# Modulation values of a two-block network on one Trainium2 core: weights laid out one column per partition, and one opening stage in place of two

## The chip, the cores and the metric

The kernel runs on one core of one Trainium2 chip. The metric is device time in microseconds (us) of one execution, lower is better; the median of three runs is quoted.

## The reference, cut to what matters

A network of two transformer-like blocks over 512 tokens of 1024 channels, all in f32. Every norm in it is modulated by values that depend on a condition vector alone:

```python
c_act = silu(c)                                # [1, 1024]
mod = c_act @ ada_w[l] + ada_b[l]              # [1, 6 * 1024], for each of two layers
sh1, sc1, g1, sh2, sc2, g2 = split(mod, 6)
hn = rms_norm(h, g) * (1 + sc1) + sh1
proj = hn @ w_in                               # [512, 1024] @ [1024, 4096]: q, f, i, g
```

Two more such products follow, one with `kv_ada_w` (2 x 1024 columns, the same condition) and one with `w_ada_2` (3 x 1024 columns, a second condition `silu(c_2)`). Together that is 17 x 1024 = 17408 columns of 1024 weights, 71 MB of f32 that are read once and used for a single row. After the projection come a gated linear recurrence (HGRN), attention, two expert layers with gathered weights and a second block; the change doesn't touch those.

## The kernel before, in words

**The modulation values.** `mod` is a tile of 128 x 136: value j of a group of 128 lies in partition j. The weights come in 136 loads of 512 KB, called modulation slabs here (tile `vring`, five slots, `NVRING = 5`; loaded by `load_vslab`, L190, from GpSimd's queue). One slab holds 512 output columns for two of the eight groups of 128 input rows: partition p has input row p of each. VectorE multiplies each row by the condition of that partition and adds it to an accumulator of 128 x 512 (`psums`, two of them): one `tensor_scalar` for the first of eight rows (L300, L488), then seven `scalar_tensor_tensor` (L304, L491), two instructions per slab. After four slabs TensorE sums the accumulator over the partitions: four matmuls of 128 columns against a vector of ones (L247, L451; in f32 each leaves two records), which put the values into PSUM bank 7. A last VectorE instruction adds the bias (L497, L2933).

**The opening.** `first_loads` (L2870) loads the vectors, the constants, an integer mask and the tokens `h` from SP's queue, starts the first five modulation slabs, and computes silu of the conditions and a softmax for the recurrence. It ends when all four loads of SP have landed. Then `first_mods` (L410) takes the first 16 modulation slabs (the shift and scale of the first norm). Beside them ScalarE squares the tokens, takes the root and scales; VectorE's part of the root waits behind slab 7. TensorE transposes the tokens (L443) while the last sums run. SP starts the first three weight slabs of the projection (`load_slab`, L165, 2 MB each, three slots) when four modulation slabs are left. With the values known, VectorE and ScalarE write `xT` (L504, L473).

**The projection.** `project` (L195) runs twice, as `in_a` for the first 256 tokens and as `in_b` for the others. Each has eight weight slabs with four jobs each (eight matmuls of 256 columns, L264, taken out of PSUM by ScalarE, L344 and L350). `in_a` takes 56 more modulation slabs on VectorE and `in_b` the last 64. In `vector_parts` (L287) VectorE may run ahead up to a count set by the job (`vectors_by`, L207); since ScalarE takes all jobs out, in `in_a` VectorE never waits for a job. TensorE does the sums of finished groups between jobs (`vector_sums`, L241). GpSimd issues the next load of a slot when its slab is used (L236). SP loads weight slab i + 3 when the jobs of slab i are out. A stage ends when the jobs and all its modulation slabs are done. Beside `in_b` runs the first half of the recurrence (`hgrn_half`), one step per job on TensorE, ScalarE and VectorE: VectorE prepares `reach` tiles (L660 to L665) and TensorE's next step (L583) waits for them.

[...]

Of the kernel before, what the change touches and what calls it, by code (L numbers as in the profile page):

```python
# [30 lines left out]
VCOLS = 512  # L31
VK = 2
NVRING = 5
NPART = 2
# [66 lines left out]
def vector_plan():  # L101

    wide = [("ada_w", 0, 6), ("ada_w", 1, 6), ("kv_ada_w", None, 2), ("w_ada_2", 0, 3)]
    return [(name, layer, c, k) for name, layer, n in wide for c in range(0, n * D, VCOLS) for k in range(0, ND, VK)]

# [6 lines left out]
def build(nc, io, out, ctx):  # L112
# [75 lines left out]
    v_loaded = sems(ctx, *[f"v_loaded{i}" for i in range(NVRING)])  # L188

    def load_vslab(eng, i):  # L190
        if i < len(vslabs):
            eng.dma_start(vring[:, i % NVRING].rearrange("p k n -> p (k n)"), io["vslabs"][i]).then_inc(v_loaded[i % NVRING], 16)  # L192


    def project(name, slab_jobs, vectors=(), after=None, beside=None, banks=range(6)):  # L195
# [9 lines left out]
        NBANK, PIECES = len(banks), ND // VK  # L205
# [5 lines left out]
        with ExitStack() as st:  # L211
            filled, vector_done, part_sum, act_out, dve_out, dve_step, act_step = sems(
                st, *[name + x for x in ("_filled", "_vector", "_part_sum", "_act_out", "_dve_out", "_dve_step", "_act_step")])
            psums = sbuf(st, name + "_psums", [P, NPART, VCOLS]) if nv else None
            taken = {"act": act_out, "dve": dve_out}
            with nc.Block(no_gpsimd_drain=True) as block:
                @block.sync
                def _(sp):
                    for i, _ in slab_jobs:


                        n = last_job[i]
                        sp.wait_ge(filled, n + 1)
                        sp.wait_ge(taken[jobs[n][1][1]], order[jobs[n][1][1]].index(n) + 1)
                        load_slab(sp, i + NRING)
                    if nv and not jobs:

                        sp.wait_ge(part_sum, VK * (nv - 4))
                        for i in range(NRING):
                            load_slab(sp, i)  # L230

                @block.gpsimd
                def _(pool):
                    for m in range(nv):

                        pool.wait_ge(part_sum, VK * (m + 1))  # L236
                        load_vslab(pool, v0 + m + NVRING)

                @block.tensor
                def _(pe):  # L240
                    def vector_sums(a, b):  # L241
                        for m in range(a, b):

                            pe.wait_ge(part_sum, ND * (m + 1))
                            for j in range(VCOLS // P):
                                col = (VCOLS // P) * (v0 // PIECES + m) + j
                                mm = nc.tensor.matmul(ps[:, 7, col:col + 1], psums[:, m % NPART, P * j:P * j + P],  # L247
                                                      ones[:, 0:1], start=True, stop=True)
                            mm.then_inc(vector_done, 1)

                    seen, done = None, 0
                    for n, (i, (mms, eng, evac)) in enumerate(jobs):
# [31 lines left out]
                def _(dve):  # L284
                    step = Chain(dve, dve_step)

                    def vector_parts(a, b):  # L287
                        for m in range(a, b):
                            i = v0 + m
                            cond = v("c_2" if vslabs[i][0] == "w_ada_2" else "c")  # L290
                            dve.wait_ge(v_loaded[i % NVRING], 16 * (i // NVRING + 1))
                            group, k0 = m // PIECES, VK * (m % PIECES)
                            if k0 == 0 and group >= NPART:

                                dve.wait_ge(vector_done, group - NPART + 1)
                            acc = psums[:, group % NPART, :]
                            for k in range(k0, k0 + VK):
                                one, part = cond[:, k:k + 1], vring[:, i % NVRING, k - k0, :]
                                if k == 0:
                                    ins = nc.vector.tensor_scalar(acc, part, one, None, ALU.mult)  # L300
                                else:

                                    dve.wait_ge(part_sum, ND * group + k)
                                    ins = nc.vector.scalar_tensor_tensor(acc, part, one, acc, ALU.mult, ALU.add)  # L304
                                ins.then_inc(part_sum, 1)
# [16 lines left out]
                    if nv:  # L322
                        dve.wait_ge(vector_done, nv // PIECES)
# [86 lines left out]
    def first_mods(nv, xn):  # L410
# [3 lines left out]
        PIECES = ND // VK  # L414
        scale, shift = mod[:, 8:16], mod[:, 0:8]
        with ExitStack() as st:
            psums = sbuf(st, "fm_psums", [P, NPART, VCOLS])
# [3 lines left out]
            (part_sum, vector_done, squared, root_in, root_mid, root_out, scaled, turned, mods_taken, norm_ready, dve_s) = sems(  # L421
                st, *["fm_" + x for x in ("part_sum", "vector", "squared", "root_in", "root_mid", "root_out", "scaled", "turned",
                                          "mods_taken", "norm_ready", "dve")])
            with nc.Block(no_gpsimd_drain=True) as block:  # L424
                @block.sync
                def _(sp):
                    sp.wait_ge(part_sum, VK * (nv - 4))
                    for i in range(NRING):
                        load_slab(sp, i)

                @block.gpsimd
                def _(pool):
                    for m in range(nv):
                        pool.wait_ge(part_sum, VK * (m + 1))
                        load_vslab(pool, m + NVRING)

                @block.tensor
                def _(pe):
# [7 lines left out]
                    groups = nv // PIECES  # L446
                    for m in range(groups):
                        pe.wait_ge(part_sum, ND * (m + 1))
                        for j in range(VCOLS // P):
                            col = (VCOLS // P) * m + j  # L450
                            mm = nc.tensor.matmul(ps[:, 7, col:col + 1], psums[:, m % NPART, P * j:P * j + P], ones[:, 0:1],  # L451
                                                  start=True, stop=True)
                        mm.then_inc(vector_done, 1)
                        if m == groups - 2:
                            for k in range(ND - 1):
                                turn(k)
                    pe.wait_ge(mods_taken, 1)
                    turn(ND - 1)

                @block.scalar  # L460
                def _(act):
                    for t in range(NT):
# [5 lines left out]
                    for t in range(NT):  # L468
                        nc.scalar.activation(xn[:, t, :], h[:, t, :], ACT.Copy, scale=ss[:, t:t + 1]).then_inc(scaled, 1)
                    act.wait_ge(norm_ready, 1)  # L470
# [5 lines left out]
                def _(dve):  # L476
                    step = Chain(dve, dve_s)
                    ve = nc.vector
                    for m in range(nv):
                        group, k0 = m // PIECES, VK * (m % PIECES)  # L480
                        dve.wait_ge(v_loaded[m % NVRING], 16 * (m // NVRING + 1))
                        if k0 == 0 and group >= NPART:
                            dve.wait_ge(vector_done, group - NPART + 1)
                        acc = psums[:, group % NPART, :]
                        for k in range(k0, k0 + VK):
                            one, part = v("c")[:, k:k + 1], vring[:, m % NVRING, k - k0, :]
                            if k == 0:
                                ins = ve.tensor_scalar(acc, part, one, None, ALU.mult)  # L488
                            else:
                                dve.wait_ge(part_sum, ND * group + k)  # L490
                                ins = ve.scalar_tensor_tensor(acc, part, one, acc, ALU.mult, ALU.add)  # L491
                            ins.then_inc(part_sum, 1)
                        if m == 7:
                            dve.wait_ge(squared, NT)
                            ve.tensor_scalar(ss[:], ss[:], 1.0 / D, EPS, ALU.mult, ALU.add).then_inc(root_in, 1)
                    dve.wait_ge(vector_done, nv // PIECES)
                    ve.tensor_tensor(mod[:, 0:16], ps[:, 7, 0:16], v("bias", 0, 16), ALU.add).then_inc(mods_taken, 1)  # L497
# [2372 lines left out]
    def first_loads():  # L2870

        with ExitStack() as st:
            e = sbuf(st, "pre_e", [P, 2, 16])
            m = sbuf(st, "pre_m", [P, H])
            loaded, h_loaded, shifted, powers, dve_s, act_s = sems(
                st, "loaded", "h_loaded", "shifted", "powers", "pre_dve", "pre_act")
            with nc.Block(no_gpsimd_drain=True) as block:
                @block.sync
                def _(sp):
                    sp.dma_start(vec[:], io["vec"]).then_inc(loaded, 16)  # L2880
                    sp.dma_start(const[:], io["const"]).then_inc(loaded, 16)
                    sp.dma_start(imask[:], io["imask"]).then_inc(loaded, 16)
# [215 lines left out]
```

## Time and profile before

| | |
|---|---|
| median of three runs | 2353.26 us (2348.24 to 2353.56) |
| the profiled execution | 2344.32 us, its span 2342.6 us |
| TensorE busy over the span | 82% |
| VectorE, ScalarE, GpSimd busy | 68%, 34%, 28% |
| memory traffic | 319 GB/s mean |
| opening until the projection starts | 0 to 48.1 us |
| `in_a`, `in_b` | 48.1 to 177.9 us, 177.9 to 357.5 us |

Busy shares are means over stages with different limits. The change lies wholly in the first 357.5 us, so the page is of use only as a frame; what follows is read from windows, from the timeline and from the waits of that stretch. PE is TensorE, PEld its weight loads, DVE VectorE, ACT ScalarE, POOL GpSimd; SPq and POOLq are the queues that issue transfers.

### The profile page before, as it was taken

To read this page: it belongs to the slowest core of one execution; us is meant where nothing else is said; L and a number is where in the kernel's file an instruction comes from. 1 tells how busy PE (TensorE), PEld (TensorE's weight loads), DVE (VectorE), ACT (ScalarE), POOL (GpSimd) and SP (SyncE) were. 2 spreads that over 40 slices of the span, in tenths; PEclk is the share of its full clock that TensorE was granted. 3 is DMA by queue.
4 is the path that set the end of the run, shared out by engine and by line. 5 is a ranking of instruction groups with operands and counts; after the bars stand their busy time and mean duration, and the time that the engine had idled before them with its cause. 6 is when DMAs were issued, how large, how long until landed. Compare 5 with 4: busy or idle time off the path is not lost. (4 is left out here: it accounts for less than half of the span.)

```text
span 2342.6 us, 32611 instructions
## 1 busy us (share of the span) xinstructions
PE 1932.3 (82%) x12376; PEld 1255.9 (54%) x12376; DVE 1598.1 (68%) x3594; ACT 801.3 (34%) x1826; POOL 662.3 (28%) x657
## 2 busy tenths in 40 slices
PE   3999997689786679888869998895887885999797
PEld 3887886565242136545526655651443442767664
DVE  5668876577968676655667798767797544368853
ACT  3112222133442342454343366334323224233222
POOL 2222110034344433344332345333344441000000
PEclk9998998899797679999989999897898996899899
DMA  8998772179999999999999999999899994222200
GB/s 330 375 372 307 255 273 109 45 304 418 392 415 421 421 415 419 419 415 419 419 414 361 409 368 419 417 408 403 341 419 411 419 419 201 99 78 82 99 11 27
DMA packets 124685, 746.57 MB, mean 319 GB/s; under 512 B 13536, under 2 KB 16608, under 8 KB 56304
## 3 DMA queue, kind: packets, MB, share of 16 engines
q0 software_dynamic: 93792, 610.66, 64.4%
q1 hardware_dynamic: 30736, 133.82, 14.8%
q8 instruction: 98, 1.61, 0.3%
q14 instruction: 59, 0.48, 0.1%
HBM read 741.02 MB, written 3.41 MB: 318 GB/s over the span
## 5 line engine op out<-in xcount | busy, mean ns | idle before, releaser
L1970 DVE CUSTOM_DVE_ANT_0 got<-got,xk 128x1024 f32<-128x1024 f32 x512 | 621.9, 1224 | 339.4 <-DMA got<-in_peer_uv,idx 335.3
L1873 POOL DMA_INDIRECT got<-in_peer_uv,idx x512 | 587.0, 1147 | 890.8 <-PE ps L1835 802.2
L1835 PE MATMUL ps<-got,diag 64*64 64x512 f32 x3936 | 581.7, 684 | 188.2 <-ACT diag L1930 131.9
L1925 ACT ACTIVATE gelu<-eye,hid 128x64 f32<-128x64 f32 x492 | 170.5, 347 | 767.2 <-DVE hid L1970 766.1
L1835 PEld LDWEIGHTS ps<-got,diag 64*64 64x64 f32 x3936 | 121.5, 144 | 446.0 <-ACT diag L1930 278.3
L1342 PE MATMUL ps<-xT,ring 128*128 128x256 f32 x928 | 233.2, 399 | 0.0
L1342 PEld LDWEIGHTS ps<-xT,ring 128*128 128x128 f32 x928 | 173.4, 195 | 74.3 <-issue 51.3
L1028 PE MATMUL ps<-xT,ring 128*128 128x256 f32 x768 | 185.2, 389 | 6.2 <-ACT xT L1143 3.5
L1930 ACT ACTIVATE diag<-gelu,gate 128x64 f32<-128x64 f32 x492 | 171.1, 348 | 46.1 <-ACT gelu L1925 1.1
L1028 PEld LDWEIGHTS ps<-xT,ring 128*128 128x128 f32 x768 | 140.2, 190 | 82.0 <-issue 56.8
L192 POOL DMA_DIRECT2D vring<-in_vslabs x136 | 72.5, 534 | 272.4 <-DVE in_b_psums L304 137.6
L1057 PEld LDWEIGHTS ps<-ring,xT 128*128 128x128 f32 x1024 | 118.2, 192 | 43.0 <-issue 38.2
L1057 PE MATMUL ps<-ring,xT 128*128 128x128 f32 x1024 | 128.1, 280 | 0.8 <-ACT xT L1176 0.8
L264 PE MATMUL ps<-xT,ring 128*128 128x256 f32 x512 | 122.2, 399 | 3.9 <-PEq L424 3.1
L264 PE MATMUL ps<-ring,xT 128*128 128x256 f32 x512 | 117.5, 387 | 0.0
L264 PEld LDWEIGHTS ps<-xT,ring 128*128 128x128 f32 x512 | 101.1, 201 | 18.6 <-issue 4.2
L264 PEld LDWEIGHTS ps<-ring,xT 128*128 128x128 f32 x512 | 97.3, 193 | 12.8
L304 DVE SCALAR_TENSOR_TENSOR in_a_psums<-vring,vec,in_a_psums 128x512 f32<-128x512 f32 x98 | 73.7, 752 | 36.7 <-DMA vring<-in_vslabs 31.5
L304 DVE SCALAR_TENSOR_TENSOR in_b_psums<-vring,vec,in_b_psums 128x512 f32<-128x512 f32 x112 | 84.1, 751 | 6.7 <-DVE in_b_psums L304 0.5
L1801 PEld LDWEIGHTS ps<-xT,ring 128*128 128x128 f32 x512 | 61.5, 198 | 23.2 <-issue 20.7
L1801 PE MATMUL ps<-xT,ring 128*128 128x128 f32 x512 | 66.5, 286 | 2.7 <-PEq L133 2.7
L781 PEld LDWEIGHTS ps<-ring,xT 128*128 128x128 f32 x512 | 60.6, 195 | 12.3 <-issue 11.4
(629 smaller groups left out, 2424.7 us busy)
## 6 DMA issues: line engine op xcount, KB each, us to landing
ring<-in_small SPq DMA_DIRECT2D x158, 512.0 KB, 7.9
vring<-in_vslabs POOLq DMA_DIRECT2D x136, 512.0 KB, 6.9
ring<-in_slabs SPq DMA_DIRECT2D x18, 2048.0 KB, 10.4
got<-in_peer_uv,idx POOLq DMA_INDIRECT x512, 13.4
h<-in_x SPq DMA_DIRECT2D x2, 2048.0 KB, 7.8
w_out<-in_slabs SPq DMA_DIRECT2D x2, 2048.0 KB, 10.2
out<-h SPq DMA_DIRECT2D x4, 512.0 KB, 2.6
bias_rows<-brow POOLq DMA_DIRECT2D x1, 1280.0 KB, 4.7
```

The lines of the kernel that those rows point to most:

```text
L192: eng.dma_start(vring[:, i % NVRING].rearrange("p k n -> p (k n)"), io["vslabs"][i]).then_inc(v_loaded[i % NVRING], 16)
L264: mm = nc.tensor.matmul(o, l, r, start=start, stop=end)
L304: ins = nc.vector.scalar_tensor_tensor(acc, part, one, acc, ALU.mult, ALU.add)
L1028: mm = nc.tensor.matmul(bank[:, 0:2 * P], w[:, k, :], xT[:, k, own], start=(k == 0), stop=(k == ND - 1))
L1057: mm = nc.tensor.matmul(bank[:, P * half:P * half + P], x[:, k, P * half:P * half + P], w[:, k, :], start=(k == 0), stop=(k == ND - 1))
L1342: mm = nc.tensor.matmul(bank[:, 0:2 * P], w[:, k, :], xT[:, k, own], start=(k == 0), stop=(k == ND - 1))
L1801: mm = nc.tensor.matmul(ps[:, bank, P * half:P * half + P], slab(Q0_SLABS[g])[:, k, c:c + P], xT[:, k, P * w:P * w + P], start=(k == 0), s ...
L1835: mm = nc.tensor.matmul(ps[to:to + HALF, i, :], diag[own, d % NDIAG, :], got[own, n % GRING, 1, 512 * g:512 * g + 512], start=(k == 0), st ...
L1873: nc.gpsimd.indirect_dma_start(out=got[:, n % GRING].rearrange("p a d -> p (a d)"), out_offset=None, in_=table, in_offset=bass.IndirectOff ...
L1925: nc.scalar.activation(gelu_of[:, n % 2, :], eye2[:], ACT.Gelu, scale=hid[:, w % 2, k:k + 1]).then_inc(gelu_done, 1)
L1930: nc.scalar.activation(diag[:, i, :], gelu_of[:, n % 2, :], ACT.Copy, scale=gate[:, w % 2, k:k + 1]).then_inc(diag_ready, 1)
L1970: nc.vector.tensor_tensor_reduce(row_in, row_in, xk[:, w % 2, :], 1.0, 0.0, ALU.mult, ALU.add, hid[:, w % 2, k:k + 1]).then_inc(dotted, 1)
```

## The change

- The weights are laid out anew on the host: a modulation slab is now one group of 128 output columns, one column per partition, with all 1024 input rows along the free axis. There are 136 slabs of 512 KB as before, one for each column of `mod`.
- The condition is needed as a row that is the same in every partition (`crow`, 128 x 2 x 1024). VectorE multiplies the identity by the condition, TensorE multiplies that by ones (`to_rows`), ScalarE copies it out (`take_row`). The second condition's row is made later in the same stage, from eight small ScalarE copies.
- One `tensor_tensor_reduce` of 128 x 1024 per slab multiplies by that row and accumulates the whole value into `mod`. The accumulators `psums`, the seven chained additions and TensorE's sums are gone.
- `first_loads` is merged into `first_mods`, with a wait for each load of its own; `h` is issued ahead of the mask. The ring has four slots instead of five, but the first twelve slabs are issued at once, eight of them into tiles that are free until the projection (`f_all`, `v_all`).
- The root's VectorE part now waits behind slab 3; SP starts the weight slabs when 11 of 16 slabs are used.

```diff
-NVRING = 5
+NVRING = 4
+NFIRST = 16
+AHEAD = 3 * NVRING
...
+    def vector_home(i):
+        if i >= AHEAD or i < NVRING:
+            return vring[:, i % NVRING, :]
+        if i < 2 * NVRING:
+            return f_all[:].rearrange("p h t -> p (h t)")[:, D * (i - NVRING):D * (i - NVRING + 1)]
+        return v_all[:, i - 2 * NVRING, :]
...
+    def vector_dot(i):
+        part = vector_home(i)
+        return nc.vector.tensor_tensor_reduce(part, part, crow[:, 1 if vslabs[i][0] == "w_ada_2" else 0, :], 1.0, 0.0, ALU.mult, ALU.add,
+                                              mod[:, i:i + 1])
...
                 def _(pool):
                     for m in range(nv):
-                        pool.wait_ge(part_sum, VK * (m + 1))
+                        pool.wait_ge(vector_done, m + 1)
                         load_vslab(pool, v0 + m + NVRING)
...
-                        if nv and n >= 2:
-                            vector_sums(done, vectors_by(n - 2) // PIECES)
-                            done = vectors_by(n - 2) // PIECES
-                    vector_sums(done, nv // PIECES)
...
-    def first_mods(nv, xn):
+    def first_mods(nv, xn, spread):
...
                 def _(sp):
-                    sp.wait_ge(part_sum, VK * (nv - 4))
+                    sp.dma_start(vec[:], io["vec"]).then_inc(vec_loaded, 16)
+                    sp.dma_start(const[:], io["const"]).then_inc(const_loaded, 16)
+                    sp.dma_start(h[:], io["x"][0].rearrange("(t p) d -> p t d", p=P)).then_inc(h_loaded, 16)
+                    sp.dma_start(imask[:], io["imask"]).then_inc(imask_loaded, 16)
+                    sp.wait_ge(vector_done, nv - 5)
                     for i in range(NRING):
                         load_slab(sp, i)
+                    sp.wait_ge(imask_loaded, 16)
...
+                    def to_rows(i):
+                        for g in range(2):
+                            mm = nc.tensor.matmul(ps[:, 6 + g, :], ones, spread[:, 4 * g:4 * g + 4, P * i:P * i + P], start=True, stop=True)
+                        mm.then_inc(summed, 1)
...
+                    pe.wait_ge(spread_c, 1)
+                    to_rows(0)
+                    for k in range(ND - 2):
+                        turn(k)
+                    pe.wait_ge(row_out, 1)
+                    pe.wait_ge(spread_c2, 1)
+                    to_rows(1)
+                    pe.wait_ge(row_out, 2)
+                    for k in range(ND - 2, ND):
+                        turn(k)
...
+                    take_row(0)
+                    act.wait_ge(h_loaded, 16)
                     for t in range(NT):
...
+                    for k in range(ND):
+                        ins = nc.scalar.activation(spread[:, k, P:2 * P], ident, ACT.Copy, scale=v("c_2")[:, k:k + 1])
+                    ins.then_inc(spread_c2, 1)
+                    take_row(1)
...
+                    for i in range(nv):
+                        wait_vslab(dve, i)
+                        vector_dot(i).then_inc(vector_done, 1)
+                        if i == 3:
                             dve.wait_ge(squared, NT)
                             ve.tensor_scalar(ss[:], ss[:], 1.0 / D, EPS, ALU.mult, ALU.add).then_inc(root_in, 1)
...
-    def first_loads():
...
-            first_loads()
...
-    arrays["vslabs"] = np.stack([by_partition(name, layer, [(c, VCOLS)], VCOLS)[:, VCOLS * k:VCOLS * (k + VK)]
-                                 for name, layer, c, k in vector_plan()])
+    arrays["vslabs"] = np.stack([np.ascontiguousarray((a[name] if layer is None else a[name][layer])[:, c:c + P].T)
+                                 for name, layer, c in vector_plan()])
```

## Rows read from the trace of the kernel before

**Rows 1.** Windows: the three stages and one stretch; (x) counts, PEclk the granted clock.
```profile
core 0: us, PE busy (x) PEld busy (x) DVE busy (x) ACT busy (x) POOL busy (x), PEclk, DMA share, GB/s
0.00:48.00 48.00, 12.69 (x64) 12.20 (x64) 27.84 (x49) 16.35 (x23) 11.48 (x25) 0.98 0.85 310
48.00:178.00 130.00, 126.32 (x625) 112.29 (x625) 79.90 (x114) 16.14 (x35) 29.71 (x56) 0.97 0.97 378
178.00:357.50 179.50, 164.68 (x992) 146.41 (x992) 143.25 (x267) 44.37 (x64) 31.52 (x59) 0.94 0.73 268
40.00:60.00 20.00, 16.66 (x74) 14.55 (x73) 8.17 (x15) 4.84 (x7) 2.12 (x4) 0.83 0.99 413
```

**Rows 2.** Timeline, opening stage: start, us, engine, line, operation, idle before, releaser.
```profile
6.75 0.17 DVE L2904 TENSOR_TENSOR pre_m<-vec 128x8 f32<-128x8 f32 x1 [6.75 <-DMA imask<-in_imask]
...
17.22 1.06 ACT L465 ACTIVATE rows<-h 128x1024 f32<-128x1024 f32 x1 [9.85 <-PEq L2877]
...
21.73 0.19 ACT L465 ACTIVATION_READ_ACCUMULATOR rows<-h 128x1 f32 x1
...
35.68 0.48 DVE L488 TENSOR_SCALAR fm_psums<-vring,vec 128x512 f32<-128x512 f32 x1
35.79 29.63 SPq L168 DMA_DIRECT2D ring<-in_slabs  x4
...
36.19 5.68 DVE L491 SCALAR_TENSOR_TENSOR fm_psums<-vring,vec,fm_psums 128x512 f32<-128x512 f32 x7
...
44.16 0.17 DVE L497 TENSOR_TENSOR mod<-ps,vec 128x16 f32<-128x16 f32 x1 [2.29 <-PE ps L451]
...
48.12 16.46 PE L264 MATMUL ps<-xT,ring 128*128 128x256 f32 x64 [3.08 <-PEq L424]
```

**Rows 3.** Line 1970, product with accumulation: ns least/median/most, first and last start, form.
```profile
L1970 DVE CUSTOM_DVE_ANT_0 got<-got,xk x512: 1210/1225/1294, 488.4 to 1960.5; 128x1024 f32<-128x1024 f32 x171
L1970 DVE DVE_READ_ACCUMULATOR2_ANT hid<- x512: 75/82/89, 489.5 to 1961.7; 128x1 f32 x171
```

**Rows 4.** Line 762, TensorE's broadcast of a row, the same columns.
```profile
L762 PE MATMUL ps<-fr_spread,const x4: 1061/1061/1222, 369.0 to 371.7; 128*128 128x512 f32 x4
```

**Rows 5.** Waits, first 380 us: waiter, releaser, us in total, times, longest.
```profile
DVE in_a_psums L304 <- DMA vring<-in_vslabs: 31.5, 11, 5.5
```

**Rows 6.** Timeline, end of the first projection and start of the second.
```profile
165.12 0.38 ACT L350 ACTIVATE g_all<-ps 128x256 f32<-128x256 f32 x1 [3.96 <-PE ps L264]
...
172.03 0.38 ACT L350 ACTIVATE g_all<-ps 128x256 f32<-128x256 f32 x1 [3.07 <-PE ps L264]
...
175.49 1.55 PE L247 MATMUL ps<-const,in_a_psums 128*128 128x1 f32 x8 [2.72 <-DVE in_a_psums L304]
...
177.88 16.43 PE L264 MATMUL ps<-xT,ring 128*128 128x256 f32 x64 [0.84 <-PEq L216]
```

**Rows 7.** DMA issues, 50 to 178 us: KB each, median us to landing.
```profile
vring<-in_vslabs POOLq DMA_DIRECT2D x56, 512.0 KB, 9.5
ring<-in_slabs SPq DMA_DIRECT2D x8, 2048.0 KB, 10.5
```

**Rows 8.** Line 192, loads of modulation weights, the whole run.
```profile
DMA to landing us min/median/max: 3.5/6.9/20.9
```

**Rows 9.** Timeline, second projection and its end.
```profile
206.12 0.56 PE L583 MATMUL ps<-h,hg_reach 128*16 128x16 f32 x16 [4.00 <-DVE hg_reach L665]
...
309.23 1.03 PE L247 MATMUL ps<-const,in_b_psums 128*128 128x1 f32 x8
...
356.74 0.23 DVE L2933 TENSOR_TENSOR mod<-ps,vec 128x64 f32<-128x64 f32 x1 [1.96 <-PE ps L247]
```

**Rows 10.** Windows, instructions on the tile vring alone: DVE busy (x), POOL busy (x).
```profile
177.80:206.00 28.20, 14.23 (x20) 4.78 (x9) 0.91 0.77 300
262.60:275.20 12.60, 5.83 (x9) 1.59 (x3) 0.99 0.79 289
333.00:355.00 22.00, 14.48 (x20) 2.65 (x5) 0.96 0.60 216
```

More of the change, by code:

```diff
@@ L103, in vector_plan @@
     wide = [("ada_w", 0, 6), ("ada_w", 1, 6), ("kv_ada_w", None, 2), ("w_ada_2", 0, 3)]
-    return [(name, layer, c, k) for name, layer, n in wide for c in range(0, n * D, VCOLS) for k in range(0, ND, VK)]
+    return [(name, layer, c) for name, layer, n in wide for c in range(0, n * D, P)]
 def program(nc, io, out):
@@ L240, in _ @@
                 def _(pe):
[L241 to L251, printed above, removed]
+                    seen = None
                     for n, (i, (mms, eng, evac)) in enumerate(jobs):
@@ L289, in vector_parts @@
                             i = v0 + m
[L290 to L305, printed above, removed]
+                            wait_vslab(dve, i)
+                            vector_dot(i).then_inc(vector_done, 1)
                     done = outs = 0
@@ L478, in _ @@
                     ve = nc.vector
[L479 to L493, printed above, removed]
+                    dve.wait_ge(vec_loaded, 16)
@@ new lines, in _ @@
+                    step(ve.tensor_tensor(v("c", 0, 16), v("c", 0, 16), e[:, 0, :], ALU.mult))
+                    dve.wait_ge(const_loaded, 16)
+                    ve.tensor_tensor(spread[:, :, 0:P], ident.unsqueeze(1).broadcast_to([P, ND, P]),
+                                     v("c").unsqueeze(2).broadcast_to([P, ND, P]), ALU.mult).then_inc(spread_c, 1)
+                    dve.wait_ge(powers, 2)
+                    step(ve.tensor_tensor(m[:], e[:, 1, 0:H], e[:, 1, H:2 * H], ALU.add))
@@ L2927, in build @@
         with ExitStack() as st_v:
-            vring = sbuf(st_v, "vring", [P, NVRING, VK, VCOLS])
-            first_loads()
+            vring = sbuf(st_v, "vring", [P, NVRING, D])
+            crow = sbuf(st_v, "crow", [P, 2, D])
             def take_mods(a, b):
                 def after(step):
-                    step(nc.vector.tensor_tensor(mod[:, a:b], ps[:, 7, a:b], v("bias", a, b - a), ALU.add))
+                    step(nc.vector.tensor_tensor(mod[:, a:b], mod[:, a:b], v("bias", a, b - a), ALU.add))
                 return after
-            pieces = ND // VK
-            first = 2 * D // VCOLS * pieces
-            middle = first + 14 * pieces
-            first_mods(first, g_all)
+            first, middle = NFIRST, NFIRST + 56
+            first_mods(first, g_all, q_all)
             def half_jobs(p):
@@ L2958, in half_jobs @@
                 return jobs
-            project("in_a", half_jobs(0), range(first, middle), take_mods(16, 16 + 4 * 14))
+            project("in_a", half_jobs(0), range(first, middle), take_mods(first, middle))
             with ExitStack() as st_a:
@@ L2970, in build @@
                     beside[e] = paced(side[e], lag)
-                project("in_b", half_jobs(1), range(middle, len(vslabs)), take_mods(16 + 4 * 14, NMOD), beside=beside,
+                project("in_b", half_jobs(1), range(middle, len(vslabs)), take_mods(middle, NMOD), beside=beside,
                         banks=(4, 5, 6))
```

127 lines of the change are left out of this document (50 added, 77 removed).

## The prediction

> **What bounds the kernel now.** The change ends with the second projection, so I read the windows of the three stages first [rows 1], then, stage by stage, what ends last. Nothing behind 357.5 us is touched: what the stages gain, the span gains.
>
> The opening lasts 48.1 us, and VectorE sets its length from 17 us on: four modulation slabs take from 35.68 to 41.87 us, 1.55 us each [rows 2], with hardly a gap. Then the last sums, the bias and `xT` follow, and the projection starts at 48.12.
>
> In `in_a` two things run close together. TensorE shows 126 of 130 us busy, and the transfers are in use for 97% of the time at 378 GB/s [rows 1]. TensorE's pace can be read from ScalarE: a job comes out every 3.45 us (3.07 idle and 0.38 busy), and every 4.34 us where a group of sums lies between [rows 6], so a group costs TensorE 0.89 us. The last job is out at 172.4. But the stage goes on: TensorE waits 2.72 us for VectorE before the last sums [rows 6], and VectorE waited for slabs for 31.5 us in this stage in one group of instructions alone [rows 5]. So the transfers end `in_a`, TensorE being 3 us behind them.
>
> In `in_b` the transfers have room (share 0.73) and TensorE is busy for 165 of 179.5 us [rows 1]. It stops where the recurrence has TensorE wait for VectorE, as at 206.12 (4.00 us) [rows 9], and at the end, where VectorE works off its last slabs and the bias waits 1.96 us for the sums.
>
> **The price of one slab.** Each slab loses two instructions, 1.55 us, and gains one. The kernel has the same form in its expert layers: 1.225 us, with a read of the accumulator of 0.082 us [rows 3]. If the read overlaps the next start the slab costs 1.225 us, if not 1.307; I take 1.27, so a slab saves 0.28 us. All 136 save 38 us of VectorE, of which only what lies on a path counts.
>
> **The opening.** Merged, the stage has no barrier, but VectorE stands behind slab 3 until all four squares are done. Before, the squares began at 17.22 and the last was read at 21.92, 4.7 us [rows 2]. The same 2 MB of `h` come with less ahead on SP's queue (the mask now follows) and with more beside them (twelve modulation slabs instead of five), so I leave the time: squares done at 21.9, the root's input at 22.1. The four slabs ahead of that must be done by then. Condition and constants are there by 6.75 us, when VectorE now begins [rows 2]; silu takes about 1 us, the product with the identity one pass of 1024, 1.22 us like [rows 3], TensorE four records of 1.061 [rows 4], ScalarE's copy about 1.06 like its squares: `crow` is there at some 14.5 us and four slabs are done at 19.6. This chain of some 8 us costs nothing as long as `h` covers it; were `h` early, it would count. Then twelve slabs, 12 x 1.27 = 15.2, end at 37.3. From the bias on all is as before: 48.12 - 44.16 = 3.96. The projection starts at **41.3** instead of 48.1: **-6.8**. ScalarE's eight small copies, the second broadcast and the last transposes lie beside these twelve slabs, and cost nothing unless they end after 37.3. Bounds: `h` 2 us earlier gives -8.8, 3 us later -3.8.
>
> The first weight slab must be there at 41.3. SP issues it after 11 slabs, 22.1 + 7 x 1.27 = 31.0 us, instead of 35.79 [rows 2]; at the median of 10.5 us [rows 7] it lands at 41.5. No cover is left here, and no wait of size either.
>
> **`in_a`.** TensorE: four jobs in 16.46 us as now [rows 2], then 28 x 3.45 = 96.6, so its work ends at 41.3 + 113.1 = 154.4; 13 groups of sums at 0.89 are gone. Transfers: from 31.0 us on, ten weight slabs of 2.097 MB and the 56 modulation slabs of this stage must come, 50.3 MB. Before, from 35.8 to 175.5, ten weight slabs and 60 modulation slabs came, 52.4 MB at 375 GB/s. The rate after is bounded by that from below and from above by 413 GB/s, which 40 to 60 us show [rows 1]. In between, I take the dips for VectorE's: 0.524 MB in 1.55 us are 338 GB/s while no weight slab is on its way, and 0.524 in 1.27 would be 413; but the ring has one slot less, and with a share of 0.97 the transfers had little left. I take 390, nearer to the lower end: 129 us, so the last slab is used at 160.0. Before, the second projection started 2.39 us after VectorE's last slab, and 1.55 of that was a group of sums [rows 6]; now 0.84, so it starts at **160.8** instead of 177.88, **-17.1**, of which 10.3 are this stage's. Bounds: at 375 GB/s 165.9 (-12.0); at 413 TensorE ends last, 155.6 with the way out (-22.3).
>
> One page of the Trainium skill speaks against this. "DMA: Bandwidth & Descriptors", section "Where 436 GB/s comes from", says that for loads from memory the memory's side, some 358 GB/s per core, is the limit and not the fabric's 435. By it the 50.3 MB would take 141 us and `in_b` start at 172; the trace has 413 GB/s over 20 us [rows 1] and speaks against it.
>
> **`in_b`.** Ahead of the first `reach` tiles VectorE works off ten slabs (20 records) [rows 10] while TensorE waits 4.00 us for it [rows 9]: -2.8. Ahead of the second such wait there are four whole slabs (9 records in that window) [rows 10]: -1.1. Between, eight groups of sums at 0.89 lie on TensorE's path (in the second projection one of 1.03 is shown as an example [rows 9]): -7.1; the two right after a wait run at about 1.55 [rows 6]: -3.1. At the end VectorE's last ten slabs [rows 10] save 2.8 and the wait of 1.96 for the sums is gone [rows 9]. Together -18.9. What is late next: two jobs will take some 9.8 us, and VectorE needs a slab every 2.45 us. With four slots a load then has 9.8 us, where the median under the heavier traffic of `in_a` was 9.5 [rows 7]; some waits may come, and I take **-18**. Bounds: only the VectorE parts and the end, -10.5 less such waits, so -9; all of it with slabs at 1.225, -20.
>
> **The sum.** -6.8 - 10.3 - 18 = -35. The profiled execution took 2344.32 us (span 2342.6); the median of the runs lies 0.4% above it. From the median, 2353.3 - 35 = **2318 us**. The bounds together give -21 to -42.
>
> **The rivals.**
> (1) The transfers hold `in_a` as they do now, at 375 GB/s or below. For it: the share of 0.97 and the lost slot. Against: the dips at VectorE's pace. At 375 the sum is -12 - 18 = -30, 2323; at 5% less, 356 GB/s, the 50.3 MB take 141 us, `in_b` starts at 173, and the sum is -5 - 18 = -23, 2330. Chance 0.22. (The Trainium skill's limit, named above, would put it at the lower of these rates.)
> (2) TensorE ends `in_a`, and nothing waits in `in_b`: -22.3 - 20 = -42, 2311. For it: 413 GB/s in the trace. Against: no 100 us of this stage showed it. Chance 0.10.
> (3) The change doesn't give what it says for a slab: the product with accumulation and its waits come to 1.55 us again. The opening gains 12 x 0.28 less (-3.4), `in_a` starts later by as much but still ends with the transfers (about -15), `in_b` keeps only the sums (-12): -27, 2326. [Rows 3] speak against it. Chance 0.05.
> (4) Slower: the four slots starve `in_b`. VectorE takes its slabs in order and prepares `reach` behind them, so a late slab stops TensorE. Seven weight slabs come in this stage. If beside each of them a load took the 20.9 us that the slowest one took [rows 8], VectorE would stand 20.9 - 9.8 = 11 us each time, 78 us in all: 2353 - 35 + 78 = 2396. It decides from 35/7 = 5 us each, a landing over 14.8 us. Against: the median of 9.5 at a share of 0.97. Chance 0.03; no change at all gets the same.
>
> **How the numbers follow.** The forecast has 0.57. The range takes in the bounds of -21 and -42, (1) to (3) and some 5 us of spread between runs: 2304 to 2337. A measurement of this kernel can tell about 0.3%, 7 us, from no change. All cases but (4) and "no change" gain over 20 us: faster 0.94, same 0.03, slower 0.03.
>
> **What would show it.** In the changed profile: the products at 1.2 to 1.3 us in line with `vring`; the first job of the projection near 41 us, with VectorE's wait for the squares behind slab 3; jobs every 3.45 us throughout `in_a`, VectorE waiting for DMA and the stage ending near 160; in `in_b` no records of 128x1 on TensorE, shorter waits for `hg_reach`, and the stage ending near 322. I am wrong if the first weight slab is late, if VectorE waits for DMA in `in_b`, or if a product takes 1.5 us or more.

## The result, and the profile after

The changed kernel takes **2337.39 us** (median of four runs, 2333.31 to 2345.64) against 2353.41 us of the kernel before (four runs, 2348.24 to 2356.46): ratio 0.9941, 95% interval 0.9916 to 0.9966. It is faster by 16 us, 0.7%. I had forecast 2318, a gain of 35, with a range of 2304 to 2337. The direction was right, the gain less than half of the forecast.

The stages say where the gain is missing (us; the forecast is the prediction's, the others are read from the timelines of two profiled executions of each kernel):

| | before | before, repeated | forecast | after | after, repeated |
|---|---|---|---|---|---|
| projection starts | 48.12 | 47.11 | 41.3 | 39.36 | 37.52 |
| `in_b` starts | 177.88 | 177.94 | 160.8 | 181.56 | 180.71 |
| bias at the end of `in_b` | 356.74 | 358.12 | about 322 | 350.24 | 345.85 |

The opening gains 8.8 us, more than forecast. `in_a` then **loses** 12.5 us (142.2 instead of 129.8), all of the opening's gain and more. `in_b` gains 10.2 instead of 18. By these two profiled executions 6.5 us are left, by the repeated ones 12.3. Behind `in_b` nothing was changed, and the rest of the span, from the last bias on, takes between 1985.9 and 1995.9 us in the four executions, in no order of kernels. So two single times can't be compared below some 10 us; the medians can, and the stages, which repeat within 1 to 3.5 us.

The windows of the changed kernel answer to [rows 1]. The third row is the stretch of `in_a` in which all jobs are done, the last two are parts of it:

```profile
core 0: us, PE busy (x) PEld busy (x) DVE busy (x) ACT busy (x) POOL busy (x), PEclk, DMA share, GB/s
0.00:39.30 39.30, 13.11 (x40) 7.84 (x40) 24.94 (x50) 20.62 (x33) 10.88 (x24) 0.74 0.95 372
39.30:150.50 111.20, 110.75 (x512) 97.20 (x512) 49.89 (x81) 16.11 (x35) 21.05 (x40) 1.00 0.93 360
150.50:181.50 31.00, 0.00 (x0) 0.00 (x0) 19.25 (x33) 0.02 (x1) 8.52 (x17) 0.54 0.90 332
181.50:351.00 169.50, 149.55 (x864) 130.13 (x864) 128.46 (x267) 44.37 (x64) 31.83 (x61) 0.92 0.77 278
...
160.00:170.00 10.00, 0.00 (x0) 0.00 (x0) 7.39 (x12) 0.00 (x0) 2.99 (x6) 0.50 0.87 302
170.00:180.00 10.00, 0.00 (x0) 0.00 (x0) 6.70 (x11) 0.00 (x0) 2.81 (x6) 0.50 0.89 316
```

TensorE is at work without a gap until 150.5 us and then does nothing for 31. VectorE isn't the bound either: 69 of 142 us busy. The traffic in this stage **fell**, from 378 GB/s [rows 1] to 354: 360 while TensorE had jobs, 332 after.

The opening, timeline of the changed kernel (start, us, engine, line, operation, idle before and releaser), to be held against [rows 2]:

```profile
16.36 1.06 ACT L478 ACTIVATE rows<-h 128x1024 f32<-128x1024 f32 x1 [5.73 <-DMA h<-in_x]
...
21.08 0.17 DVE L522 TENSOR_SCALAR fm_ss<-fm_ss 128x4 f32<-128x4 f32 x1 [3.66 <-ACT rows L478]
21.16 1.22 DVE L211 CUSTOM_DVE_ANT_0 f_all<-f_all,crow 128x1024 f32<-128x1024 f32 x1
22.30 0.08 DVE L211 DVE_READ_ACCUMULATOR2_ANT mod<- 128x1 f32 x1
22.30 1.22 DVE L211 CUSTOM_DVE_ANT_0 f_all<-f_all,crow 128x1024 f32<-128x1024 f32 x1
...
35.02 0.18 DVE L524 TENSOR_TENSOR mod<-mod,vec 128x16 f32<-128x16 f32 x1
35.31 1.02 ACT L466 ACTIVATE crow<-ps 128x1024 f32<-128x1024 f32 x1 [4.59 <-PE ps L447]
...
36.23 2.78 ACT L491 ACTIVATE xT<-ps,mod,fm_norm_a 128x512 f32<-128x512 f32 x4
...
39.36 5.85 PE L268 MATMUL ps<-xT,ring 128*128 128x256 f32 x26 [1.88 <-PEq L413]
```

The squares are the cover that the prediction named: VectorE waits 3.66 us for them behind slab 3. From there on a product starts every 1.14 us, the read of the accumulator and even the tail of the product lying beside the next one. By kind of instruction, line 211 (ns least/median/most, first and last start) answers to [rows 3]:

```profile
L211 DVE DVE_READ_ACCUMULATOR2_ANT mod<- x136: 80/83/86, 11.9 to 350.1; 128x1 f32 x136
L211 DVE CUSTOM_DVE_ANT_0 vring<-vring,crow x128: 1215/1225/1228, 10.8 to 349.0; 128x1024 f32<-128x1024 f32 x128
```

The end of `in_a`, the same kernel's timeline; compare [rows 6]:

```profile
136.78 14.14 SPq L167 DMA_DIRECT2D ring<-in_slabs  x2
136.84 0.53 POOL L200 DMA_DIRECT2D vring<-in_vslabs  x1 [0.72 <-DVE mod L211]
...
140.21 1.23 DVE L211 CUSTOM_DVE_ANT_0 vring<-vring,crow 128x1024 f32<-128x1024 f32 x1 [0.99 <-DMA vring<-in_vslabs]
...
141.74 0.53 POOL L200 DMA_DIRECT2D vring<-in_vslabs  x1 [1.70 <-DVE mod L211]
...
146.69 0.38 ACT L336 ACTIVATE g_all<-ps 128x256 f32<-128x256 f32 x1 [3.07 <-PE ps L268]
...
148.54 1.23 DVE L211 CUSTOM_DVE_ANT_0 vring<-vring,crow 128x1024 f32<-128x1024 f32 x1 [7.09 <-DMA vring<-in_vslabs]
...
150.14 0.38 ACT L336 ACTIVATE g_all<-ps 128x256 f32<-128x256 f32 x1 [3.07 <-PE ps L268]
...
180.74 0.22 DVE L2909 TENSOR_TENSOR mod<-mod,vec 128x56 f32<-128x56 f32 x1
...
181.56 23.84 PE L268 MATMUL ps<-xT,ring 128*128 128x256 f32 x96 [31.46 <-PEq L235]
```

At 136.78 SP issues a weight slab. The modulation slab issued beside it, at 136.84, is used at 148.54, 11.7 us later. In between VectorE used what had been on its way, at 141.74 all four slots were loading, and GpSimd could issue nothing more. A weight slab isn't even needed for that: the last of this stretch was issued at 150.59 and landed 9.5 us later, and from 160 to 180 us, with modulation slabs alone, the traffic was lowest, 302 and 316 GB/s (last two windows above).

VectorE's waits for slabs in `in_a` (waiter, releaser, us in total, times, longest): the kernel before, in a second group of instructions that belongs to [rows 5], and the changed kernel:

```profile
DVE in_a_psums L300 <- DMA vring<-in_vslabs: 11.0, 3, 5.6
```
```profile
DVE vring L211 <- DMA vring<-in_vslabs: 72.3, 28, 7.2
```

With the 31.5 us of [rows 5], 42.5 us in 14 waits became 72.3 us in 28.

### The profile page after: what moved, and what is told of

Its sections match the earlier page's. It is cut to its first block and busy times, and to the rows that moved or that the text cites. A ratio compares the mean times of both kernels' runs of the same rounds, so it can differ in the third digit from the quotient of the medians.

```text
span 2343.9 us, 31974 instructions
## 1 busy us (share of the span) xinstructions
PE 1904.0 (81%) x12112; PEld 1219.7 (52%) x12112; DVE 1571.3 (67%) x3595; ACT 804.9 (34%) x1836; POOL 666.5 (28%) x657
## 5 line engine op out<-in xcount | busy, mean ns | idle before, releaser
L1369 PE MATMUL ps<-xT,ring 128*128 128x256 f32 x928 | 231.7, 397 | 0.0
L211 DVE CUSTOM_DVE_ANT_0 vring<-vring,crow 128x1024 f32<-128x1024 f32 x128 | 154.4, 1224 | 111.4 <-DMA vring<-in_vslabs 104.5
L1055 PE MATMUL ps<-xT,ring 128*128 128x256 f32 x768 | 185.3, 389 | 4.0 <-ACT xT L1181 2.5
L268 PE MATMUL ps<-xT,ring 128*128 128x256 f32 x512 | 117.5, 391 | 33.3 <-PEq L235 31.5
L1084 PE MATMUL ps<-ring,xT 128*128 128x128 f32 x1024 | 128.1, 280 | 0.8 <-ACT xT L1203 0.8
L268 PEld LDWEIGHTS ps<-ring,xT 128*128 128x128 f32 x512 | 99.1, 195 | 13.9
L808 PEld LDWEIGHTS ps<-ring,xT 128*128 128x128 f32 x512 | 61.5, 197 | 12.4 <-issue 11.4
L808 PE MATMUL ps<-ring,xT 128*128 128x128 f32 x512 | 66.7, 286 | 0.0
```

The source lines that it names most:

```text
L211: return nc.vector.tensor_tensor_reduce(part, part, crow[:, 1 if vslabs[i][0] == "w_ada_2" else 0, :], 1.0, 0.0, ALU.mult, ALU.add, mod[:, ...
L268: mm = nc.tensor.matmul(o, l, r, start=start, stop=end)
L808: mm = nc.tensor.matmul(ps[:, 4 + n % 4, P * part:P * part + P], xT[:, k, c0:c0 + P], w[:, k, :], start=(k == 0), stop=(k == ND - 1))
L1055: mm = nc.tensor.matmul(bank[:, 0:2 * P], w[:, k, :], xT[:, k, own], start=(k == 0), stop=(k == ND - 1))
L1084: mm = nc.tensor.matmul(bank[:, P * half:P * half + P], x[:, k, P * half:P * half + P], w[:, k, :], start=(k == 0), stop=(k == ND - 1))
L1369: mm = nc.tensor.matmul(bank[:, 0:2 * P], w[:, k, :], xT[:, k, own], start=(k == 0), stop=(k == ND - 1))
```

## The experiments

The first question was what holds `in_a` at 354 GB/s (50.30 MB in 142.2 us). My theory, A: the number of slots, since a slab can only be asked for when a slot is free. Its rivals: the transfers were at their limit, or the new layout itself is slower to load.

**Eight slots, five slots (r8a, r5a).** On the changed kernel, the ring gets four or one more slots during `in_a`, in tiles of the recurrence that are free until `in_b` (its state, scores and two others); the slot used longest ago is loaded next. r5a has a 1 where r8a has a 4.

```diff
+OWN_SLOTS, GATE_SLOTS, GATE_UNTIL = 4, 0, MIDDLE
...
+        k = min(free, key=lambda k: last_use[k])
...
+            if k < NVRING + OWN_SLOTS:
+                return own_tiles[("state", "scores", "kend", "reach0")[k - NVRING]].rearrange("p h x -> p (h x)")
```

Expected with eight slots:

> The changed kernel with eight slots instead of four for the modulation slabs of the first projection (four more in tiles that are free until the second); the second projection keeps four. Theory A (slots): beside each weight slab only as many modulation slabs come as there are slots; with eight, the 7 that TensorE's 13.8 us per weight slab call for are there. The first projection then ends with its jobs, 150 to 155 us instead of 181; the second keeps its 169.5 us and ends near 323 instead of 351. Theory B (rate): the bytes come at the rate that the mixture of the two queues allows, 354 GB/s as measured; slots change nothing and the first projection ends at 176 to 181.

Expected with five:

> The changed kernel with five slots for the first projection, as many as the kernel before had; the second projection keeps four. Theory A: 4 slots gave 0.40 slabs per us between 60 and 140 us; five give about 0.50, and the first projection ends between 157 and 166 us. Theory B: 176 to 181.

**The kernel before with four slots (before4)**, which separates the slots from the layout and from the product:

```diff
-NVRING = 5
+NVRING = 4
```

> The kernel before with four slots instead of five and nothing else. Theory A: its 0.48 slabs per us between 80 and 160 us fall to 0.38 to 0.40, and the first projection ends at 195 to 205 us instead of 177. Theory B: it ends at 176 to 180 as with five.

**The changed kernel once more (again)**, with no edit:

> The changed kernel once more, to see how its stages vary from one execution to the next. Both theories: the first projection ends at 178 to 184 us, the second at 348 to 355; what is left of the spread of the whole time (2333 to 2346 us) lies behind 360 us.

Measured, one run of each on the same chip, beside 2354.07 us for the kernel before: r8a 2312.41, r5a 2331.56, before4 2366.65, again 2343.45 us. Windows of 80 us in the middle of `in_a`, first the changed kernel with four slots, then r5a, then r8a; a slab is two of the DVE instructions, and the last three columns are PEclk, DMA share and GB/s:

```profile
60.00:140.00 80.00, 80.00 (x372) 70.43 (x371) 38.10 (x62) 11.62 (x26) 16.34 (x31) 1.00 0.92 352
```
```profile
60.00:140.00 80.00, 80.00 (x372) 70.42 (x372) 41.82 (x68) 11.40 (x25) 18.05 (x34) 1.00 0.98 383
```
```profile
60.00:140.00 80.00, 80.00 (x372) 70.42 (x372) 49.67 (x81) 11.38 (x25) 20.95 (x40) 1.00 1.02 415
```

TensorE does the same in all three. Slabs in 80 us: 31, 34, 40.5; traffic 352, 383, 415 GB/s. `in_b` starts at 181.56 (180.71 in the repetition), at 170.23 and, with eight slots, at 155.36, when TensorE has stood for 4.94 us:

```profile
155.36 23.62 PE L297 MATMUL ps<-xT,ring 128*128 128x256 f32 x96 [4.94 <-PEq L266]
```

r8a came out as theory A had it in `in_a`. r5a did so in direction only: 34 slabs in 80 us are 0.425 per us where A had 0.50, and `in_b` began at 170.2 where A had 157 to 166 and B 176 to 181. A fifth slot gave 9% more slabs, not the full quarter. In the repetition `in_b` ended at 345.85, earlier than the 348 to 355 that I had expected.

The same holds for the old layout. The kernel before with five slots, then with four, from 80 to 160 us:

```profile
80.00:160.00 80.00, 80.00 (x407) 71.38 (x406) 52.92 (x75) 10.63 (x23) 19.98 (x38) 1.00 0.97 375
```
```profile
80.00:160.00 80.00, 80.00 (x407) 71.28 (x407) 42.60 (x60) 10.61 (x23) 15.87 (x30) 1.00 0.90 342
```

In this window 37.5 slabs became 30, exactly four fifths. The last bias of `in_a` came at 192.05 us, earlier than I had expected, and 8 us of the delay lay in the opening, so `in_a` alone lost some 7 (136.8 us instead of 129.8). Over the whole stage the traffic fell by 13%, from 378 [rows 1] to 330 GB/s; the stage grew by less, since fewer bytes fell into it: its first weight slabs were issued 19.7 us ahead of it, not 12.3.

So the slots set the pace, under either layout. With five slots the changed kernel's `in_a` takes 132.4 us (37.87 to 170.23), 2.6 more than that of the kernel before, at the same traffic (380 and 378 GB/s). The lost slot thus accounts for some 10 of the 12.5 us. To the other 2.6 fits that more bytes fell into the stage, 50.3 MB instead of 49.0, some 3 us at this rate. That the product or the layout is at fault no run shows.

**Bytes or transfers (halves, halves_col).** Is it the 2 MB of the four slots that count (A1), or the number of transfers (A2)? In the changed kernel each slab is loaded by two transfers, once of 64 partitions each, once of 512 columns each.

```diff
-            eng.dma_start(vector_home(i), io["vslabs"][i]).then_inc(v_ahead[i] if i < AHEAD else v_loaded[i % NVRING], 16)
+            for p in (0, P // 2):
+                eng.dma_start(vector_home(i)[p:p + P // 2], io["vslabs"][i][p:p + P // 2]).then_inc(
+                    v_ahead[i] if i < AHEAD else v_loaded[i % NVRING], 16)
```

> The changed kernel with each modulation slab loaded by two transfers of 256 KB (64 partitions each) into the same slot: four slots, the same bytes on their way, twice the transfers. Theory A1 (bytes on their way): nothing changes, 0.39 to 0.41 slabs per us between 60 and 140 us, the first projection ends at 178 to 184 us. Theory A2 (number of transfers on their way): as with eight slots, 0.50 slabs per us, end at 153 to 158 us.

```diff
+            for c in (0, D // 2):
+                eng.dma_start(vector_home(i)[:, c:c + D // 2], io["vslabs"][i][:, c:c + D // 2]).then_inc(
+                    v_ahead[i] if i < AHEAD else v_loaded[i % NVRING], 16)
```

> As the run with two transfers of 64 partitions per slab, which told nothing because the transfers themselves became slow (279 GB/s at a share of 1.03): now each slab comes by two transfers of 512 columns over all 128 partitions, 2 KB per partition. Theory A1 (bytes on their way): 0.38 to 0.41 slabs per us between 60 and 140 us, end of the first projection at 178 to 186 us. Theory A2 (number of transfers on their way): 0.50 slabs per us, end at 153 to 158 us. If the whole rate falls far below 346 GB/s at a full share, this tells nothing either.

One run of each: halves took 2422.63 us (before: 2353.72), halves_col 2338.06 (before: 2354.72). The same window of each, halves first:

```profile
60.00:140.00 80.00, 78.45 (x352) 68.70 (x353) 28.09 (x45) 11.65 (x25) 21.53 (x42) 0.96 1.03 279
```
```profile
60.00:140.00 80.00, 80.00 (x372) 70.52 (x371) 34.68 (x57) 11.38 (x25) 29.66 (x56) 1.00 0.91 346
```

Halves by columns: twice the transfers at the same bytes, and 346 instead of 352 GB/s. So the number of transfers on their way isn't what counts, and A2 falls. A1 fits, if not to the digit (28.5 slabs in 80 us are 0.36 per us where it had 0.38 to 0.41; `in_b` begins at 185.31, within its range). Slots of another size were not tried, so whether slots count or the bytes in them is not shown. The halves by partitions say nothing on this question, since they bring a cost of their own (see the last section).

**Where `in_b` lost (late_b).** VectorE was to be out of TensorE's way sooner, but the first `reach` step came 29.74 us after the start of `in_b` instead of 28.24 before (in the repetitions of the two kernels 29.46 instead of 30.38). Theory C: ScalarE's exponentials, which stand behind its work of taking the jobs out, bound this step now; theory D: the modulation slabs still do. late_b lets `in_b` begin its slabs after six jobs only.

```diff
+            if beside:
+                return -(-nv * max(n - 5, 0) // (len(jobs) - 6))
```

> The changed kernel, with the modulation slabs of the second projection taken from the seventh job on instead of from the first. What bounds the start of the second projection, where I had counted 2.8 us for VectorE's shorter slabs and none came? Theory C: ScalarE's exponentials, which stand behind its evacuations; then the first reach step comes 25 to 27 us after the stage's start instead of 29.7 (only the two slabs behind the exponentials go away). Theory D: VectorE's slabs themselves, ten of 1.15 us and a wait of 1.65: then it comes at 17 to 20 us. The end of the stage will be later in either case.

2348.0 us (before: 2351.81). Timeline of late_b, start of `in_b`:

```profile
178.59 23.03 PE L270 MATMUL ps<-xT,ring 128*128 128x256 f32 x96 [26.71 <-PEq L237]
...
199.50 0.21 DVE L675 COPY hg_el<-h 128x64 f32<-128x64 f32 x1 [7.28 <-ACT rows L587]
...
203.56 0.56 PE L612 MATMUL ps<-h,hg_reach 128*16 128x16 f32 x16 [1.94 <-DVE hg_reach L694]
```

With no slab ahead of it the step comes 24.97 us after the start, at the edge of C's 25 to 27 and far from D's 17 to 20, and VectorE stands 7.28 us for ScalarE. That is C: however fast the slabs, this step can't gain more than 28.24 - 24.97 = 3.3 us (5.4 against the repetition). The slabs left out here are paid for later (`in_b`'s bias at 352.43).

**A version that beats both (r10_6), and the kernel before repeated (before_again).** r10_6 has ten slots in `in_a`, and two of them, in rows of `g_all` that the projection fills last, are kept until late in `in_b`; ScalarE waits for their last user before job 24.

```diff
+OWN_SLOTS, GATE_SLOTS, GATE_UNTIL = 4, 2, MIDDLE + 42
...
+            return g_all[:, 2 + k - NVRING - OWN_SLOTS, :]
...
+                        if n == 24 and nv and v0 == MIDDLE and GATE_UNTIL > MIDDLE:
+                            act.wait_ge(vector_done, GATE_UNTIL - MIDDLE)
```

> The changed kernel with ten slots in the first projection and six in the second (two more in the half of the gate tile that is written last). Theory A: at eight slots the first projection moved 415 GB/s and ended at 155 us, so two more add at most 2 us there (153 to 155); in the second the late slabs go, the 2 us or so that TensorE still loses behind them too, and it takes 162 to 166 us instead of 166 to 170; the whole is 30 to 40 us faster than the kernel before (2313 to 2324 in the median). Theory B (the rate of the mixture): refuted for the first projection by the run with eight slots; if it holds for the second, that keeps 166 to 170 us.

For the repetition:

> The kernel before once more. If the spread of whole times lies behind the stages that were changed, the first projection ends at 176 to 178 us and the second at 356 to 358 again, whatever the whole time (2344 to 2357).

r10_6 took **2308.25 us** (median of five, 2305.82 to 2317.31) against 2351.81 (nine): ratio 0.9807, 95% interval 0.9788 to 0.9826. Window and two rows of its timeline:

```profile
60.00:140.00 80.00, 80.00 (x372) 70.44 (x371) 50.51 (x82) 11.38 (x25) 20.35 (x39) 1.00 1.02 416
```
```profile
154.77 23.08 PE L297 MATMUL ps<-xT,ring 128*128 128x256 f32 x96 [5.95 <-PEq L266]
...
318.45 0.22 DVE L2935 TENSOR_TENSOR mod<-mod,vec 128x64 f32<-128x64 f32 x1
```

The stages came as expected, the whole some 5 us faster. TensorE still stands for 5.95 us ahead of `in_b`, which then takes 163.7 us to its bias, against 168.7 in the changed kernel (165.1 in the repetition, 165.2 in r8a, which has four slots there too). The two further slots of `in_b` are thus worth 1.5 to 5 us, no more than the stage varies by. Ten slots bring no more traffic in `in_a` than eight. The repetition of the kernel before had its stages where they were (177.94 and 358.12) and a time of 2355.67: what differs from its first profiled execution, 2344.32, lies behind them.

**Another split (r10_6m48).** In r10_6 `in_a` still ended some 5 us after its jobs, so I moved eight slabs from `in_a` to `in_b`.

```diff
-MIDDLE = NFIRST + 56
+MIDDLE = NFIRST + 48
```

> The kernel with ten and six slots, and eight modulation slabs moved from the first projection to the second (48 and 72). With ten slots the first projection waits for transfers at 416 GB/s for 5.9 us after its last job; eight slabs less are 10 us of transfers, so it ends with its jobs at 150 (4 to 5 us earlier). The second takes 8 products of 1.15 us more on VectorE, of which those before the first reach step and after the last matmuls count, some 2 to 4 us. In all 0 to 3 us faster than with 56 and 64: 2305 to 2312 us in the median.

2312.59 us (four runs, 2309.78 to 2317.76; before 2353.72; ratio 0.983, 0.9801 to 0.9859), where I had expected 2305 to 2312: no gain over r10_6. Its timeline:

```profile
151.16 20.96 PE L297 MATMUL ps<-xT,ring 128*128 128x256 f32 x96 [1.33 <-PEq L266]
...
319.41 0.23 DVE L2935 TENSOR_TENSOR mod<-mod,vec 128x72 f32<-128x72 f32 x1
```

`in_b` starts 3.6 us earlier than in r10_6 and takes 4.6 longer to its bias (168.3 instead of 163.7): what one stage saves the other pays.

## Why the prediction was wrong, step by step

**The opening** (-6.8 forecast, -8.8 measured) was right in its order: squares, root behind slab 3, twelve slabs in a row, bias. `h` was there 0.9 us earlier than I took it to be, and the twelve slabs took 13.9 us instead of 15.2, since product and read overlap more than either of my two values had it. The condition's row was out at 10.6 us instead of 14.5, since VectorE began at 3.09 and not at 6.75; the squares covered that, as I had said. One thing costed at nothing wasn't free: ScalarE's copy of the second row (from 35.31, 1.02 us) came after the bias and held its share of `xT` until 36.23, so that the way from bias to projection took 4.34 us instead of 3.96.

**The rate in `in_a` is the step that failed.** I had: "the ring has one slot less, and with a share of 0.97 the transfers had little left. I take 390, nearer to the lower end", with 375 GB/s as the lower bound. TensorE's part of that step came out (sums gone, a job every 3.45 us to the end, last job at 150.1). The transfers' part did not: from SP's first issue (29.29) to the bias (180.74) they took 151 us instead of 129. The trace has 356 GB/s over this stretch (379 before, from 35.8 to 175.5), where I took 390. Three things were wrong. First, the lower bound was taken from a kernel with **five** slots, though the change takes one away; before4 shows that this alone turns 375 into 342 GB/s in its window and 378 into 330 over the stage. Second, I read the DMA share of 0.97 as nearly full. It isn't a limit: the share went from 0.92 to 1.02 while the traffic rose by 18%. Third, the 50.3 MB were too few: with the jobs out at 150.5, SP issued an eleventh weight slab, the third one of `in_b`, and it came among the last modulation slabs; 356 GB/s over 151.45 us are 53.9 MB. Of the 22 us too many, the rate makes 12 and the bytes 10. VectorE's faster product could not shorten a stage in which VectorE was already waiting for slabs; the waits only grew, from 42.5 to 72.3 us. What the product gained in `in_a` was therefore nothing, and the lost slot made it a loss.

The Trainium skill ("DMA: Bandwidth & Descriptors", section "Where 436 GB/s comes from") has loads from memory bound at about 358 GB/s by the memory's side. The 354 GB/s of the changed kernel look like its proof; r8a and r10_6, with 415 and 416 GB/s over 80 us of the same loads, show that they are not.

**`in_b`** (-18 forecast, -10.2 measured, -15.0 from repetition to repetition). By its parts, against [rows 9]:
- Start to the first `reach` step: forecast -2.8, measured +1.5 (-0.9 from repetition to repetition, so next to nothing). I counted VectorE's slabs alone; the step also needs ScalarE's exponentials, and after the change VectorE waits 2.57 us for them, and then 1.65 us for a slab. late_b shows the floor, -3.3 without a single slab ahead of it.
- From there to the second restart of TensorE: forecast about -6 for the sums and -1.1 for VectorE's slabs, measured -5.5 (-6.0 from repetition to repetition). The sums were worth what they were said to be worth: TensorE's own work shrank by 6.8. The slabs brought nothing: TensorE stood 6.03 us ahead of that restart, 4.67 before.
- From there to the state's update: about -5 forecast, -1.7 measured (-4.1 from repetition to repetition). Here VectorE waited 8.14 us for a slab, TensorE stood 1.77 us behind it, and the next 16 records took 5.39 us instead of 3.70: the granted clock, 1.00 up to 303, fell after that stop to 0.50, the lower level of 1.2 GHz (304.5 to 306). The rows of the changed kernel's timeline for these parts:

```profile
203.21 0.21 DVE L673 COPY hg_el<-h 128x64 f32<-128x64 f32 x1 [2.57 <-ACT rows L585]
...
209.87 1.23 DVE L211 CUSTOM_DVE_ANT_0 vring<-vring,crow 128x1024 f32<-128x1024 f32 x1 [1.65 <-DMA vring<-in_vslabs]
...
211.30 0.61 PE L610 MATMUL ps<-h,hg_reach 128*16 128x16 f32 x16 [5.90 <-DVE hg_reach L692]
...
298.73 1.23 DVE L211 CUSTOM_DVE_ANT_0 vring<-vring,crow 128x1024 f32<-128x1024 f32 x1 [8.14 <-DMA vring<-in_vslabs]
...
300.98 1.53 PE L610 MATMUL ps<-rows,h 128*96 128x16 f32 x16 [1.77 <-DVE h L692]
302.36 5.39 PE L268 MATMUL ps<-ring,xT 128*128 128x256 f32 x16
...
350.24 0.23 DVE L2909 TENSOR_TENSOR mod<-mod,vec 128x64 f32<-128x64 f32 x1
```

- From there to the bias: -4.8 forecast, -4.6 measured (-4.1 from repetition to repetition).

The waits of which the prediction said "some waits may come" did come: nine, 30.4 us together, four of them of 5 to 8 us, where the kernel before had none in this stage. Two stood in TensorE's way, the two shown: 1.65 us ahead of the first `reach` step, and 8.14 us.

**The rivals.** (1), transfers that hold `in_a`, named the place, and its worst rate, 356 GB/s, is the one that the trace has; but with only 50.3 MB to come it put the start of `in_b` at 173, and it started at 181.6. (4), four slots that starve a stage, had the mechanism and looked for it in `in_b`, where the traffic is lighter; it decided in `in_a`, where I had the slot's loss in one half-sentence and gave it no price. (2) is what r10_6 came near to: `in_a` ends some 5 us after TensorE's jobs, six waits are left in `in_b`, 2308 us where (2) had 2311. By the stages r10_6 gains 38 us (bias of `in_b` at 318.45 instead of 356.74), (2) had 42, so that the totals lie so close is in part luck. (3) fell: the product costs what [rows 3] said.

**The sum with what was measured:** -8.8 + 12.5 - 10.2 = -6.5 in the first profiled execution, -9.6 + 12.4 - 15.0 = -12.3 from repetition to repetition, and 16 between the medians (the interval gives 8 to 20). Why the part behind 358 us varies by 10 us from one execution to the next stays open.

## What to carry to other kernels

Where a ring of buffers is filled by transfers, its number of slots times the size of a slot is the traffic that can be under way. Here that set the rate, beside larger transfers and, at the end of `in_a`, without them, until at eight slots more of them brought nothing. So price a removed slot like a removed instruction, up to the full proportion of slots: from five to four the slabs per us in a window of 80 us fell by 20% in the old form and by 9% in the new, and the whole of `in_a` grew by 5% and 7%. A faster consumer in a stage where the consumer already waits for its data gained nothing here; the room that its new form takes (here `crow`, 8 KB in each partition, in place of 4 KB of accumulators and one slot of 4 KB) can cost more than the form saves, and tiles that lie idle in that stage can give the room back, as in r8a.

## What the runs showed of the hardware that I had not expected

- **The DMA share isn't a gauge of what is left.** At a share of 0.92, 0.98 and 1.02 the traffic was 352, 383 and 415 GB/s; in halves it was 279 GB/s at the highest share of all, 1.03.
- **Transfers over 64 partitions are dear.** In the one run that tried them, two transfers of 64 partitions in place of one of 128 took the traffic from 352 to 279 GB/s and the time up by some 85 us; two of 512 columns over all partitions left it at 346. The weight slabs beside them suffered too, in `in_a` 15.0 us at the median from issue to landing instead of 10.6. The Trainium skill ("DMA: Bandwidth & Descriptors", section "Rules for kernel authors") advises against splitting a load into partition halves, since the two would only follow one another; the runs agree with the advice, and show a loss where the page leads one to expect no gain. Its cause no run here shows.
- **A product with accumulation overlaps its successor.** It is recorded with 1.225 us, and in a row one starts every 1.14 us, the accumulator's read (0.083 us) included.
